# Order of the prologue: rows of x and the two shared projections in 256-column pieces first, memory tokens after; half of the low weight parts on VectorE

**Trace summary.** One profiled execution on the slowest core, in us unless ns is written; L12 is line 12 of the kernel. 1 busy time (PEld: TensorE's weight loads), 2 busy tenths in 40 slices (PEclk: granted clock), 3 DMA queues, 4 the chain that ended last, 5 costly groups with the idle time before them and its releaser, 6 DMA issues.

```text
span 739.4 us, 12267 instructions
## 1 busy us (share of the span) xinstructions
PE 720.5 (97%) x3908; PEld 594.9 (80%) x3908; DVE 430.9 (58%) x916; ACT 321.5 (43%) x727; POOL 235.5 (32%) x204
## 2 busy tenths in 40 slices
PE   7999999999999999999999999999999988999996
PEld 6888788888878888887888888788878866888885
DVE  6874335676773667777367677636767793422231
ACT  5771333454543445464344536434453643431410
POOL 3563132234423223442322334232243451311210
PEclk9999999999999999999999999999999999999999
DMA  7662121111042001104210110520030389434111
GB/s 264 204 195 58 29 57 30 29 29 30 1 131 68 29 28 29 28 0 140 60 29 28 29 28 0 143 57 29 28 89 1 88 241 263 153 105 142 59 59 53
DMA packets 83155, 56.61 MB, mean 77 GB/s; under 512 B 36400, under 2 KB 75312, under 8 KB 83120
## 3 DMA queue, kind: packets, MB, share of 16 engines
q1 hardware_dynamic: 83120, 56.25, 27.1%
HBM read 45.75 MB, written 10.49 MB: 76 GB/s over the span
## 4 chain that ended last, share of the span: by engine, by line
PE 87%; issue 4%; DMA 3%; DVE 3%; POOL 2%; ACT 0%; SPq 0%; DVEq 0%; POOLq 0%
PE acc L1285 17%; PE acc L1286 17%; PE acc L1287 17%; PE score L1285 3%; PE score L1287 3%; PE score L1286 3%; PE score L1413 3%; PE trans L1285 3%; PE trans L1287 3%; PE trans L1286 3%; PE score L1415 3%; PE trans L1434 2%; POOL w_lo L805 2%; PE score L1491 2%; PE mixo L1285 2%
## 5 line engine op out<-in xcount | busy, mean ns | idle before, releaser
L1285 PE MATMUL acc<-x_hi,w_hi 128*128 128x512 f32 x544 | 218.4, 401 | 0.3 <-POOL w_lo L805 0.3
L1286 PE MATMUL acc<-x_lo,w_hi 128*128 128x512 f32 x544 | 214.8, 395 | 0.0
L1287 PE MATMUL acc<-x_hi,w_lo 128*128 128x512 f32 x544 | 214.6, 395 | 0.0
L805 POOL TENSOR_TENSOR w_lo<-w_raw,w_hi 128x512 fp32r<-128x512 f32 x86 | 113.6, 1342 | 194.4 <-ACT w_hi L549 194.4
L1287 PEld LDWEIGHTS acc<-x_hi,w_lo 128*128 128x128 f32 x544 | 102.0, 187 | 24.9
L1285 PEld LDWEIGHTS acc<-x_hi,w_hi 128*128 128x128 f32 x544 | 102.2, 188 | 23.2 <-issue 1.8
L1286 PEld LDWEIGHTS acc<-x_lo,w_hi 128*128 128x128 f32 x544 | 102.1, 188 | 20.7
L654 ACT ACTIVATE logits<-logits,stats_b 128x256 f32<-128x256 f32 (+3 forms) x64 | 52.6, 824 | 47.9 <-DVE stats_b L1088 47.9
L1080 DVE CUSTOM_DVE_ANT_0 logits<-score,b_bias 128x512 f32<-128x512 f32 (+1 forms) x96 | 53.8, 598 | 23.3 <-PE score L1415 20.0
L549 ACT ACTIVATE w_hi<-w_raw 128x512 fp32r<-128x512 f32 x86 | 49.4, 624 | 26.1 <-PE acc L1287 20.6
L663 ACT ACTIVATE p_hi<-trans 128x512 fp32r<-128x512 f32 x56 | 32.5, 595 | 64.8 <-PE trans L1434 40.6
(11 more groups left out here) (196 smaller groups left out, 1318.8 us busy)
## 6 DMA issues: line engine op xcount, KB each, us to landing
w_raw<-in_w_in SPq DMA_DIRECT2D x68, 256.0 KB, 3.4
wo_raw<-in_w_out SPq DMA_DIRECT2D x22, 256.0 KB, 5.8
mix_raw<-mixed SPq DMA_DIRECT2D x8, 576.0 KB, 6.2
w_raw<-in_w_mem_kv SPq DMA_DIRECT2D x16, 256.0 KB, 3.9
logits<-in_x SPq DMA_DIRECT2D x8, 512.0 KB, 4.3
x_res<-in_x SPq DMA_DIRECT2D x8, 512.0 KB, 3.3
out_y<-y_row SPq DMA_DIRECT2D x16, 256.0 KB, 2.1
mixed<-gate_a SPq DMA_DIRECT2D x4, 512.0 KB, 3.1
```

The source lines that it names most:

```text
L805: last = pool.tensor_tensor(w_lo[:, slot, cols], w_raw[:, slot, cols], w_hi[:, slot, cols].bitcast(F32), ALU.subtract)
L1285: pe.matmul(out, a_hi, b_hi, start=start, stop=False, skip_group_check=True)
L1286: pe.matmul(out, a_hi, b_lo, start=False, stop=False, skip_group_check=True)
L1287: return pe.matmul(out, a_lo, b_hi, start=False, stop=stop, skip_group_check=True)
```

**Timings so far.**

| what | value |
|---|---|
| time, median of 3 runs | 741.4 us (741.15 to 741.52) |
| the profiled execution's own time, and its span | 741.15 us, 739.4 us |
| TensorE busy (PE), share of the span | 720.5 us, 97% |
| VectorE (DVE), ScalarE (ACT), GpSimd (POOL) busy | 430.9, 321.5, 235.5 us |
| turning one row tile, 8 matmuls, on PE | 1.09 us |
| PE busy in 20 to 30, in 30 to 40, in 52 to 64 us | 8.86 of 10, 9.19 of 10, 12.00 of 12 us |
| granted clock of TensorE in every stretch of the first 120 us | 1.00 |

**Reference program.**

```python
hn = rmsnorm(x, g_norm); proj = hn @ w_in
aq, ak, av, ag, bq, bk, bv, bg, mq, mg = jnp.split(proj, IN_SPLITS, axis=-1)
a_out = swa_sink_attention(aq, ak, av, ...)        # 8 heads share 2 heads of ak and av (128 columns each)
b_out = rmsnorm(diff_attention(bq, bk, bv, lam, ...), b_subln_g) * (1 - lam_init)
memn = rmsnorm(mem, g_mem)                         # 256 rows
m_out = memory_attention(mq, memn, w_mem_kv)       # mk, mv = memn @ w_mem_kv, 8 tiles of 128 columns
gated = concat([a_out * silu(ag), b_out * silu(bg), m_out * silu(mg)])
y = rmsnorm(x + gated @ w_out, g_final)
```

**Patch.** The rows of x come first, and the memory rows are the last two of the ten row tiles. The projections AV and AK are done in four pieces of 256 columns, each as soon as its two row tiles are split, with one row tile turned after each product. The eight memory tiles follow, with the turning of AV and of the memory values between them. GpSimd makes the first half of each low weight tile of the prologue and VectorE the second. The dummy matmuls that ran while TensorE had nothing to do are fewer and narrower.

```diff
-BUSY = (32, ((0, 512), (8, 512), (16, 512), (32, 512)), ((64, 512), (0, 516), (0, 576)))
+BUSY = (32, 12, 16)
+MEM_TILES = 8
+ROWS = ST + MEM // P
@@ loads
+            load_x(0)
+            load_x(1)
             sp.dma_start(g_norm_b[:, :], g_norm.partition_broadcast(P)[:, 0, :]).then_inc(gnorm_full, 16)
+            load_tile(w_in_v, 0, AV, None)
+            for r in (2, 3):
+                sp.wait_ge(rows_done, r - 1)
+                load_x(r)
+            load_tile(w_in_v, 1, AK, None)
+            for r in (4, 5):
+                sp.wait_ge(rows_done, r - 1)
+                load_x(r)
...
+            for m in range(MEM_TILES):
+                sp.wait_ge(w_lo_done, m + 1)
+                sp.wait_ge(w_lo_half, m + 1)
+                load_mem_tile(m)
@@ ScalarE
+            row_stats(0)
+            row_stats(1)
+            for r in range(ROWS):
+                rows_hi(r)
+                if r < 2:
+                    split_hi(r)
+                if r + 2 < ROWS:
+                    row_stats(r + 2)
+            for n in range(2, PRE_TILES - 1):
+                split_hi(n)
@@ GpSimd
+            for n in range(PRE_TILES):
+                pool.wait_ge(w_hi_done, 2 * n + 1)
+                pool.tensor_tensor(w_lo[:, n % 2, 0:HALF], w_raw[:, n % 2, 0:HALF],
+                                   w_hi[:, n % 2, 0:HALF].bitcast(F32), ALU.subtract).then_inc(w_lo_done, 1)
@@ VectorE
+            def second_lo(n):
+
+                dve.wait_ge(w_hi_done, 2 * n + 2)
+                dve.tensor_tensor(w_lo[:, n % 2, HALF:2 * HALF], w_raw[:, n % 2, HALF:2 * HALF],
+                                  w_hi[:, n % 2, HALF:2 * HALF].bitcast(F32), ALU.subtract).then_inc(w_lo_half, 1)
...
+            normalise(0)
+            normalise(1)
+            for r in range(ROWS):
+                rows_lo(r)
+                if r < 2:
+                    second_lo(r)
...
+                if r + 2 < ROWS:
+                    normalise(r + 2)
+                if r == 4:
+                    take_av(0)
+                    take_ak(0)
+                if r == ST:
+                    take_av(1)
+                    second_lo(2)
+            take_ak(1)
+            second_lo(3)
+            for m in range(2):
+                take_mem(m)
+                second_lo(4 + m)
@@ TensorE
+            spread(0)
+            keep_busy(BUSY[1])
+            spread(1)
+            keep_busy(BUSY[2])
+            for r in range(4):
+                pe.wait_ge(t_free, 4 * r + 4)
+                for n in range(2):
+                    project_rows(n, r)
+                    spread(2 * r + 2 + n)
+            pe.wait_ge(t_free, 2 * ROWS)
+            for m in range(2):
+                project_mem(m)
+            pe.wait_ge(const_made, 6)
+            pe.wait_ge(acc_free, 3)
+            av_spread(0)
+            project_mem(2)
+            av_spread(1)
+            project_mem(3)
+            av_spread(2)
+            av_spread(3)
+            project_mem(4)
+            pe.wait_ge(acc_free, 8)
+            project_mem(5)
+            mv_spread(0)
+            mv_spread(1)
+            project_mem(6)
+            project_mem(7)
```

More of the change, by code:

```diff
@@ L306, in build @@
         w_lo_done = sem("w_lo_done")
+        w_lo_half = sem("w_lo_half")
         mem_full = [sem("mem_full0"), sem("mem_full1")]
@@ L405, in load_tile, with load_x, load_mem_tile @@
                         sp.dma_start(dst[:, ks, :], view[:, ks, bass.ds(cols, P)]).then_inc(raw_full[slot], 16)
[L408 to L412, removed]
-            sp.dma_start(g_norm_b[:, :], g_norm.partition_broadcast(P)[:, 0, :]).then_inc(gnorm_full, 16)
-            load_tile(w_mem_v, 1, 4 * P, None)
-            sp.dma_start(rows_raw[1], x_rows[:, 1, :]).then_inc(rows_full[1], 16)
+            def load_x(r):
+                sp.dma_start(rows_raw[r % 2], x_rows[:, r, :]).then_inc(rows_full[r % 2], 16)
+            def load_mem_tile(m):
+                load_tile(w_mem_v, m % 2, (m * P + 4 * P) if m < 4 else (m - 4) * P, None)
+            load_x(0)
+            load_x(1)
+            sp.dma_start(g_norm_b[:, :], g_norm.partition_broadcast(P)[:, 0, :]).then_inc(gnorm_full, 16)
+            load_tile(w_in_v, 0, AV, None)
[6 more added lines that the diff above has]
+                load_x(r)
             for j, v in enumerate((lq1, lk1, lq2, lk2)):
@@ L419, in _ @@
             sp.dma_start(subln, subln_g.rearrange("l p -> p l")).then_inc(consts_full, 16)
[L420 to L430, removed]
+            for r in (6, 7):
+                sp.wait_ge(rows_done, r - 1)
+                load_x(r)
+            for par in range(2):
+                sp.dma_start(mem_raw[par][:, :], mem_rows[:, par, :]).then_inc(mem_full[par], 16)
+            sp.dma_start(g_mem_b[:, :], g_mem.partition_broadcast(P)[:, 0, :]).then_inc(gmem_full, 16)
+            for m in range(MEM_TILES):
+                sp.wait_ge(w_lo_done, m + 1)
+                sp.wait_ge(w_lo_half, m + 1)
+                load_mem_tile(m)
             for w in range(2):
                 sp.wait_ge(w_lo_done, PRE_TILES - 1 + w)
+                sp.wait_ge(w_lo_half, PRE_TILES - 1 + w)
                 load_tile(w_in_v, w, TILES[w][1], 4 * DK)
@@ L555, in split_hi, with row_stats @@
                 if n >= 2:
-                    act.wait_ge(acc_full, n - 1 if n < PRE_TILES else n)
+                    act.wait_ge(acc_full, n + 1)
                 take_w_hi(slot)
[L559 to L565, removed]
+            def row_stats(r):
+                par = r % 2
+                raw = rows_raw[par] if r < ST else mem_raw[par]
+                act.wait_ge(*((rows_full[par], 16 * (r // 2 + 1)) if r < ST else (mem_full[par], 16)))
+                if r >= 2:
+                    act.wait_ge(t_full, 2 * r - 2)
+                act.activation(rows[par], raw[:, 0:D], ACT.Square, accum_out=ssq[:, par:par + 1]).then_inc(rows_sq, 1)
                 act.wait_ge(rows_sq, r + 1)
@@ L568, in row_stats, with rows_hi @@
                    .then_inc(rows_std, 1)
+            def rows_hi(r):
+                for u in range(2):
+                    act.wait_ge(t_full, 2 * r + u + 1)
+                    out = x_hi[:, 4 * u:4 * u + 4, r * P:(r + 1) * P] if r < ST else \
+                        mem_hi[:, 4 * u:4 * u + 4, (r - ST) * P:(r - ST + 1) * P]
+                    act.activation(out, trans[:, u, :].rearrange("p (k n) -> p k n", k=4), ACT.Copy).then_inc(t_hi, 1)
             act.wait_ge(const_made, 1)
             act.activation(std[:, 0:1], eps, ACT.Sqrt)
-            for par in range(2):
-                row_stats(mem_raw, par, (mem_full[par], 16), None, par)
@@ L608, in start @@
                 def start():
-                    act.wait_ge(t_free, 22)
+                    act.wait_ge(t_free, PRE_T)
                     act.wait_ge(s_full, h * NS)
@@ L912, in _, with normalise @@
             dve.memset(k_lo[:, :, :].bitcast(F32), 0.0).then_inc(zeros_made, 1)
-            dve.wait_ge(gmem_full, 16)
-            def normalise(raw, par, gain, r):
+            def normalise(r):
+                par = r % 2
+                raw, gain = (rows_raw, g_norm_b) if r < ST else (mem_raw, g_mem_b)
                 one = slice(par, par + 1)
@@ L935, in normalise, with rows_lo @@
                                          in1=gain[:, :], op0=ALU.mult, op1=ALU.mult).then_inc(rows_done, 1)
-            for par in range(2):
-                normalise(mem_raw, par, g_mem_b, par)
-            for par in range(2):
+            def rows_lo(r):
                 for u in range(2):
[L941 to L944, removed]
@@ L945, in _ @@
-            dve.wait_ge(gnorm_full, 16)
[L946 to L969, removed]
+                    dve.wait_ge(t_hi, 2 * r + u + 1)
+                    ks, cols = slice(4 * u, 4 * u + 4), slice((r % ST) * P, (r % ST + 1) * P)
+                    lo, hi = (x_lo, x_hi) if r < ST else (mem_lo, mem_hi)
+                    dve.tensor_tensor(lo[:, ks, cols], trans[:, u, :].rearrange("p (k n) -> p k n", k=4),
+                                      hi[:, ks, cols].bitcast(F32), ALU.subtract).then_inc(t_free, 1)
@@ new lines, in second_lo, with take_av, take_ak @@
+            def second_lo(n):
+                dve.wait_ge(w_hi_done, 2 * n + 2)
+                dve.tensor_tensor(w_lo[:, n % 2, HALF:2 * HALF], w_raw[:, n % 2, HALF:2 * HALF],
+                                  w_hi[:, n % 2, HALF:2 * HALF].bitcast(F32), ALU.subtract).then_inc(w_lo_half, 1)
+            def take_av(s):
+                dve.wait_ge(acc_full, 2 * s + 1)
+                dve.tensor_copy(av_t[:, CHUNK + s * HALF:CHUNK + (s + 1) * HALF], acc[:, 0, :]).then_inc(acc_free, 1)
+            def take_ak(s):
+                dve.wait_ge(acc_full, 2 * s + 2)
+                dve.tensor_copy(a_k[:, CHUNK + s * HALF:CHUNK + (s + 1) * HALF], acc[:, 1, :]).then_inc(acc_free, 1)
@@ new lines, in take_mem @@
+            def take_mem(m):
+                dve.wait_ge(acc_full, 4 + m + 1)
```

(123 more changed lines are left out.)

**After the run.** The edit cost 1.5% of the run time.

The changed kernel takes 752.32 us (median of 4 runs, 751.27 to 755.05) against 741.39 us before, 10.9 us more. The ratio estimated over the runs is 1.0154 with a 95% interval of 1.0133 to 1.0175 (the quotient of the two medians is 1.0147). Its runs lie 3.8 us apart; those of the kernel before lay 0.4 us apart here, and 0.8 and 1.9 us in the two later series. The profiled execution took 751.27 us, with a span of 749.5 us.

What follows compares the result with a forecast made beforehand. The prediction took TensorE as the prologue's limit. It summed 1.5 us later start, 5 us pair waits and 4 us before memory, less 3 us of ended waits, to 7.5 us more: 748.5 us, between 743 and 755, slower 0.80.

Steps and rivals of the forecast that it cites:

- That TensorE is the limit and its work stays the same: Prologue: TensorE already the limit, about 31 of 34.4 us busy; matmuls of half the width come twice as often.
- The later start, put at 1.5 us: First product: VectorE scales the third tile of x before finishing the second, so the start comes 1 to 2 us later.
- The waits between pairs, put at 5 us: Later AV/AK pairs: each waits for high and low parts of the row tile just turned, three times, about 5 us together.
- The wait before the first memory product, put at 4 us: Before the first memory tile: high parts 0.59 and 1.25, low half 0.68, low parts 1.36, about 4 us of TensorE idle.
- The 3 us of old waits that were to end: Between 17.33 and 51.71 us: only about 3 us of TensorE waiting there to win, subtracted from the sum.
- The way in which it would have been faster: Prologue: products start by about 16 us, pairs hardly wait, GpSimd's work halved; first head some 1 us earlier, 740.4 us; faster 0.12.

**Why the prediction was right, and where its sum was short.**

The forecast was 748.5 us, between 743 and 755, and slower; 752.3 us was measured. The mechanism was the forecast one: TensorE waits for the row tile turned last.

The main cause: in the new order each pair of pieces, and the first memory product, needs a row tile that TensorE turned immediately before, and the high and low parts of that tile stand in the queues of ScalarE and VectorE behind work that could have waited. TensorE stood still for 1.84, 3.08, 1.84 and 4.35 us at these seams, where the old order kept it supplied (0.85 us at most), and ran two products at the lower clock. With the order mended at the seams and all the rest of the change left in, the kernel took 743.8 us and not 752.3: the weights' high part was made earlier on ScalarE, row tiles were turned in the middle of a product, copies of accumulators went out of the way of low parts, and six small loads behind those of x. With the halves on VectorE alone in the old order it took 741.1 us against 741.4.

- **That TensorE is the limit and its work stays the same** held. A product of 24 matmuls of 256 columns took 2.9 us at the full clock, where the kernel before took about 2.8, and 8.5 of the lost 10.9 us came back without any change to the pieces.
- **The later start, put at 1.5 us,** came to 1.1 us (18.43 against 17.33 us). The reason given, that VectorE scales the third row tile before it finishes the second, is in the chain that ended last (2.2 us with its small steps), and so is VectorE's low half of the first weights (1.3 us). But VectorE also began 1.46 us later, as it waited for the gains of the norm until 8.07 us (6.61 us before), whose load is issued behind two row tiles of x. That alone is more than the delay, so the size came out in part by luck.
- **The waits between pairs, put at 5 us,** came to 6.8 us. Two were near the estimate at 1.84 us each. The third, 3.08 us, was undersized: VectorE copies two finished accumulators, 0.60 us each, ahead of the low parts of the row tile that TensorE needs.
- **The wait before the first memory product, put at 4 us,** came to 4.35 us, by the chain that was forecast (last row's high part, weights' high parts, low half of the weights, low parts of the row). Within it the low half was put at 0.68 us and took 1.34 us. Moving the weights' high parts ahead of the last row on ScalarE, and nothing else, cut this wait to 1.6 us and the time by 2.9 us.
- **The lower clock was left out of the sum**, though the prologue's dummy matmuls were cut by the diff and the sum itself had waits of several microseconds. In the profiled execution it cost 2.9 us: two products took 4.3 and 4.5 us and not 2.9, at granted clocks of 0.65 and 0.64, directly behind the 3.08 and 4.35 us stops. This is the largest term that the sum lacks. Filling those two waits with dummy matmuls changed the time by 1.6 us, which is not clear of the noise, and the clock fell at another place.
- **The 3 us of old waits that were to end** did end (3.1 us by the windows of the trace before), but 1.2 us of new waits came late in the prologue, before a memory product and before the first head.
- **The arithmetic:** the terms add up to 7.5 us, which is 748.9 us and not the 748.5 us written down. The terms of the faster way (1.3 us earlier, 4 us of wait, 3 us that end) come to 0.3 us earlier and not 1 us.
- **The way in which it would have been faster**, products from about 16 us on and pairs that hardly wait, failed on both counts. Even with the order at the seams mended the first product began at 19.2 us, and the kernel was still 0.3% slower than before. There the turning of the first row tile took 2.0 us and not 1.1, at a granted clock of 0.64 and 0.51 in 10 to 12 and 12 to 14 us, and stood in the chain to the first product.

What stays open: how much of the loss the clock makes in an average run, since its low stretches move from run to run. Time and mean clock do not go together in the kernel with the order mended: its longest run, the profiled 744.5 us, had the highest mean clock (0.997), and the others took 742.4 to 743.9 us at 0.992 to 0.993. The dummy matmuls that the change cut ahead of the first product were not put back by themselves; they were still missing at 743.8 us, so beside the mended order they can stand for no more than a part of the last 2.4 us. In the sum up to the first head 1.2 us are not assigned. A later wait for the output weights, which was 1.5 us shorter in the profiled execution of the changed kernel, varied between 2.3 and 5.2 us in the other profiles; it hid a part of the loss there, which no term had forecast.

**What to carry to other kernels.**

When an order is changed, look at every seam for the newest data that the next product needs, and write down what stands ahead of it in the queue of each engine on the way: a helper's work that could wait is paid by the engine that is the limit. Where two engines take turns on one chain, give their programs the same order: here ScalarE had the last row before the weights and VectorE the weights before the last row, and putting the weights first on both cut the wait from 4.35 to 1.6 us. A stop of the matmul engine is to be priced with the slower matmuls that may come behind it, and turning the row tile half a product earlier can shorten it (from 1.84 to 0.68 and 0.38 us here).

**What the runs showed of the hardware.**

The clock's low stretches are not tied to a place in the program. The changed kernel and the one with a single pair of ScalarE instructions moved run the same work up to 54 us. One was low in a part of 10 to 16 us and at 38.6 to 42 us, the other at 19.3 to 23 and 29.2 to 34 us. The length of a stop alone does not tell what follows it, either. A stop of 1.84 us was followed by the full clock in one profile and by 0.62 or 0.64 in others, and a stop of about 3.1 us by 0.65 in the changed kernel and by the full clock with the single pair moved (24 matmuls from 41.53 us in 2.9 us). The Trainium skill, "TensorE: Matmul & The Clock Gate", section "What's actually happening", says that the number of slow matmuls at a kernel's start varies from run to run of one kernel; the traces here, one of each kernel, show it only as far as two kernels do the same work.

The low half of the weights took VectorE 1.37 us while GpSimd made the other half, and 0.67 us while GpSimd was idle. From the timeline of the changed kernel (start us, us):

```profile
61.94 0.67 DVE L950 TENSOR_TENSOR w_lo<-w_raw,w_hi 128x512 fp32r<-128x512 f32 x1
67.38 1.37 DVE L950 TENSOR_TENSOR w_lo<-w_raw,w_hi 128x512 fp32r<-128x512 f32 x1 [0.82 <-ACT w_hi L562]
```

```profile
66.91 1.30 POOL L814 TENSOR_TENSOR w_lo<-w_raw,w_hi 128x512 fp32r<-128x512 f32 x1 [5.56 <-ACT w_hi L562]
```

GpSimd was done at 68.21 us (66.91 and 1.30), and VectorE 0.54 us later. GpSimd was not slowed (1.30 us), and VectorE did most of its work, as it looks, after GpSimd had ended. An estimate from these numbers: both halves on GpSimd in turn take 2.6 us at 1.28 us each, and shared they took 1.84 us (66.91 to 68.75), so sharing saved 0.7 of the second 1.28 us. The Trainium skill, "SBUF — State Buffer", section "SBUF: two separate sides", says that an operation of VectorE with two inputs from SBUF and one of GpSimd that reads SBUF exclude each other for the whole instruction, the one that starts first going first. These durations agree to about 0.1 us: 0.54 us were left to VectorE behind GpSimd, against 0.67 us for the whole operation alone.
